# Recurrent stage of a hybrid decoder step: bank of the last head's modulation rows, order of the first key copies, place of a logarithm

### What is the reference?

```
mod  = silu(c) @ w_ada + b_ada                      # six modulation vectors
hn   = rmsnorm(x) * (1 + sc1) + sh1
q, k, v, xl, gl = split(hn @ w_in)                  # 8 heads of 128, then 1024 + 1024 channels
prompt:  z = q k^T * SCALE + bias;  lm = where(mask, log_sigmoid(-z), 0)
         w = exp(log_sigmoid(z) + reversed_cumsum(lm) - lm);  o = w @ v
sample:  the same on the 8 new rows, then over 8 pages of 128 cached keys and
         values for each sequence, last page first
xc   = causal_conv4(xl)                             # recurrent group, 8 blocks
r, i = sigmoid(xc @ w_a + b_a), sigmoid(xc @ w_x + b_x)
a    = exp(-8 * r * softplus(-lambda));  h = scan(a, sqrt(1 - a^2) * i * xc)
lru  = h * gelu(gl)
x    = x + gt1 * (concat(attn, lru) @ w_out)
x    = x + gt2 * ConvFFN(rmsnorm(x) * (1 + sc2) + sh2)
```

### What was edited?

1. The rows of the last head's modulation are turned into PSUM bank 3 and no longer into bank 4. TensorE does so after the wait for `rq_taken`, and waits for VectorE to have taken them (`mod_taken`) behind the block that follows the scores, no longer ahead of the scores.
2. ScalarE's short chain on lambda (`c8`: Abs, Exp, Ln, Relu) moves from behind the last head's output to the chain on the self scores, whose steps it shares.
3. ScalarE copies the left halves of the first two pages ahead of the Gelu of the first block, and that of the third ahead of the rounding of a weight block (`hi(u, 7)`). VectorE copies the right halves of the first three ahead of its `lo(u, 7)`.
4. The logarithm of the pages' softplus is split off and runs one point later, in the second turn behind the copy of point 1.

```diff
@@ TensorE @@
             pe.wait_ge(sem("sample_taken"), NH - 1)
-            turn_mod(mod_rows_q, 5, 4, 7 + NH)
             pe.wait_ge(sem("rq_taken"), NH)
-            pe.wait_ge(sem("mod_taken"), 8 + NH)
+            turn_mod(mod_rows_q, 5, 3, 7 + NH)
             scores(NH)
             lru_block(0, 1)
+            pe.wait_ge(sem("mod_taken"), 8 + NH)
             turn_kv(NH)
@@ ScalarE @@
                 ch.link(act.activation(psp[:], psp[:], ACT.Exp, scale=-1.0))
+
+            def log_pages():
                 act.activation(psp[:], psp[:], ACT.Ln, bias=1.0).then_inc(sem("lz_pages"), 1)
...
             act.wait_ge(sem("self_z"), 1)
+            lam = vec[:, V_LAM:V_LAM + NL]
+            ch.step(act.activation(c8[:, 0, :], lam, ACT.Abs))
             ch.link(act.activation(wsl, zsf, ACT.Abs))
+            ch.step(act.activation(c8[:, 0, :], c8[:, 0, :], ACT.Exp, scale=-1.0))
             ch.link(act.activation(wsl, wsl, ACT.Exp, scale=-1.0))
             act.activation(wsl, wsl, ACT.Ln, bias=1.0).then_inc(sem("self_exp"), 1)
+            ch.link(act.activation(c8[:, 0, :], c8[:, 0, :], ACT.Ln, bias=1.0))
+            act.activation(c8[:, 1, :], lam, ACT.Relu, scale=-1.0).then_inc(sem("c8_parts"), 1)
             hi(u, 6)
...
             take_o(NH)
-            lam = vec[:, V_LAM:V_LAM + NL]
-            ch.link(act.activation(c8[:, 0, :], lam, ACT.Abs))
-            ch.link(act.activation(c8[:, 0, :], c8[:, 0, :], ACT.Exp, scale=-1.0))
-            ch.link(act.activation(c8[:, 0, :], c8[:, 0, :], ACT.Ln, bias=1.0))
-            act.activation(c8[:, 1, :], lam, ACT.Relu, scale=-1.0).then_inc(sem("c8_parts"), 1)
+            take_left(0, 0)
+            take_left(0, 1)
             act.wait_ge(sem("v_stored"), 16 * NH)
...
             take_gl(0)
+            take_left(0, 2)
             hi(u, 7)
 
-            for p in range(16):
+            for p in range(3, 16):
                 take_left(0, p)
...
                         softplus_pages(s)
+                    if s is not None and p == (9 if s else 1):
+                        log_pages()
@@ VectorE @@
-            take_mod(5, M_QKV + 35, 4, 7 + NH)
+            take_mod(5, M_QKV + 35, 3, 7 + NH)
...
             dve.wait_ge(sem("c8_ready"), 1)
+            for p in range(3):
+                take_right(0, p)
             lo(u, 7)
-
-            for p in range(16):
+            for p in range(3, 16):
                 take_right(0, p)
```

### What did one profiled run look like?

The page is one execution under the profiler, slowest core; times in us unless marked ns, Lnnn a source line. Parts: engine busy times, 40 slices in busy tenths (PEclk is TensorE's granted clock), DMA queues, the critical chain, the costliest instruction groups (busy, mean ns, idle before and its releaser), DMA issues.

```text
span 2962.5 us, 60832 instructions
## 1 busy us (share of the span) xinstructions
PE 2849.8 (96%) x24051; PEld 2710.0 (91%) x24051; DVE 1775.0 (60%) x2771; ACT 1208.2 (41%) x1472; POOL 290.5 (10%) x544
## 2 busy tenths in 40 slices
PE   5899999989999999689999999999999999999999
PEld 2689999868888899689999999999999999999999
DVE  3433433544444423688888888888888755555553
ACT  3255555545444311454444444444444422222222
POOL 0000000121222000011111111111111000000000
PEclk8999999999999999899999999999999999999999
DMA  9996556367677777243333333333333633333323
GB/s 329 316 264 168 162 165 169 101 198 232 208 228 225 212 218 206 59 117 98 116 110 98 115 110 98 115 109 99 115 109 100 209 107 104 109 104 109 104 83 106
DMA packets 608980, 444.51 MB, mean 150 GB/s; under 512 B 14569, under 2 KB 556127, under 8 KB 607469
## 3 DMA queue, kind: packets, MB, share of 16 engines
q1 hardware_dynamic: 583874, 357.68, 41.1%
q0 software_dynamic: 23904, 84.15, 8.9%
q10 hardware_dynamic: 1044, 0.43, 0.1%
HBM read 408.14 MB, written 34.06 MB: 149 GB/s over the span
## 4 chain that ended last, share of the span: by engine, by line
PE 87%; DVE 4%; DMA 4%; ACT 3%; issue 1%; SPq 0%; ACTq 0%; DVEq 0%; POOLq 0%
PE ps L740 42%; PE ps L1170 36%; PE ps L756 2%; DMA xr<-in_w_ada_dram 1%; DMA wide_act<-in_w_ada_dram 1%; PE ps L967 1%; PE ps L982 1%; DMA ada_o<-in_w_ada_dram 1%; PE ps L848 1%; PE ps L820 1%; PE ps L971 1%; ACT w_hi L1275 1%; PE ps L882 1%; PE ps L1015 1%; PE ps L764 0%
## 5 line engine op out<-in xcount | busy, mean ns | idle before, releaser
L1170 PE MATMUL ps<-ops,w_hi 128*128 128x288 f32 x4608 | 921.5, 296 | 1.0 <-DVE w_lo L2206 1.0
L1170 PEld LDWEIGHTS ps<-ops,w_hi 128*128 128x128 f32 x4608 | 742.3, 189 | 1.4 <-DVE w_lo L2206 1.4
L1170 PE MATMUL ps<-ops,w_lo 128*128 128x288 f32 x2304 | 679.6, 295 | 0.0
L1806 DVE TENSOR_TENSOR w_lo<-raw,w_hi 128x1024 fp32r<-128x1024 f32 x240 | 293.5, 1225 | 633.0 <-ACT w_hi L1275 632.0
L740 PE MATMUL ps<-gs,w_hi 128*128 128x288 f32 x3072 | 533.9, 296 | 0.0
L1275 ACT ACTIVATE w_hi<-raw 128x1024 fp32r<-128x1024 f32 x240 | 253.3, 1057 | 659.2 <-PE ps L740 640.7
L740 PEld LDWEIGHTS ps<-gs,w_hi 128*128 128x128 f32 x3072 | 452.2, 189 | 0.0
L1170 PEld LDWEIGHTS ps<-ops,w_lo 128*128 128x128 f32 x2304 | 437.7, 190 | 0.0
L740 PE MATMUL ps<-act_hi,w_hi 128*128 128x288 f32 x1792 | 402.8, 306 | 4.0 <-DVE act_lo L2178 2.7
L740 PE MATMUL ps<-act_hi,w_lo 128*128 128x288 f32 x1792 | 384.8, 296 | 0.0
L740 PE MATMUL ps<-act_lo,w_hi 128*128 128x288 f32 x1792 | 384.6, 296 | 0.0
(11 more groups left out here) (372 smaller groups left out, 3169.9 us busy)
## 6 DMA issues: line engine op xcount, KB each, us to landing
raw<-in_w_up_dram SPq DMA_DIRECT2D x120, 512.0 KB, 4.3
raw<-in_w_down_dram SPq DMA_DIRECT2D x128, 384.0 KB, 3.3
raw<-in_w_in_dram SPq DMA_DIRECT2D x80, 512.0 KB, 5.4
ada_q<-in_w_ada_dram SPq DMA_DIRECT2D x80, 512.0 KB, 5.5
page<-in_cache_k_dram POOLq DMA_DIRECT2D x64, 512.0 KB, 4.6
page<-in_cache_v_dram POOLq DMA_DIRECT2D x64, 512.0 KB, 4.7
ada_o<-in_w_ada_dram SPq DMA_DIRECT2D x48, 512.0 KB, 6.5
ax<-in_w_up_dram SPq DMA_DIRECT2D x48, 512.0 KB, 5.1
```

Of the source, the lines that this page charges most:

```text
L1170: mm = pe.matmul(ps[:, bank, 0:HALF], w[slot][:, kk, :], moving(i, kk, low), start=i not in ADDED and kk == 0 and w is w_hi and not low, s ...
L1806: dve.tensor_tensor(w_lo[s][:], raw[s][:], w_hi[s][:].bitcast(F32), ALU.subtract).then_inc(lo_done, 1)
```

### What were the times without the change?

| | |
|---|---|
| median of 3 runs | 2966.27 us (2963.0 to 2967.12) |
| the profiled execution: time, span | 2964.49 us, 2962.5 us |
| TensorE busy | 2849.8 us, 96% of the span |
| VectorE busy | 1775.0 us, 60% |
| ScalarE busy | 1208.2 us, 41% |
| GpSimd busy | 290.5 us, 10% |
| mean granted TensorE clock | 0.984 |

### Faster or slower?

New time over old: 0.9977, so close to no change.

The changed kernel takes 2957.78 us in the median (2953.09 to 2965.82, 9 runs), the kernel before 2966.8 us (2963.0 to 2967.6, 9 runs beside it). The ratio of the two is 0.9977, 95% interval 0.9968 to 0.9985. On 2966.8 us that is 6.8 us less, between 4.5 and 9.5; the medians alone lie 9.0 us apart.

What follows compares the result with a forecast made beforehand. The prediction took TensorE to bound the kernel, held up by the order of work on ScalarE and VectorE. Its terms, 1.5 + 1.2 - 0.4 + 5.5 = 7.8 us less, gave 2958.5 us, range 2953.5 to 2963.5.

Steps and rivals of the forecast that it cites:

- The scores could start 1.5 us sooner: Last head's scores: with the modulation rows in another bank they start when the key rows are ready, 1.5 us less.
- Half of 2.5 us for the clock: Last head's scores: a shorter gap may keep the clock up, worth some 2.5 us; half counted, 1.2 us less.
- 0.4 us for the lambda chain ahead of the self softplus: Self scores: two lambda steps of 0.20 us each now precede the self softplus TensorE waits for, 0.4 us more.
- The third page scored 6 us earlier: First key pages: with three copies first, the third page is scored near 597 instead of 603.16, some 6 us earlier.
- From there the pace is that of copies and page loads as before: Pages after the third: pace unchanged, since a load is issued when a page is turned; 5.5 us expected to stay.
- page loads that set the pace: Key pages: earlier scores only meet longer page waits, leaving added 0.4 us and fallen clock; about 2968 us, slower chance 0.04.
- Nothing for the later logarithm: Behind the first pages: a score starts about 2.3 us earlier, but the first gate comes no earlier; no gain counted.

### Why was the prediction right in its sum, and where its steps missed?

The cause of the faster kernel is that TensorE waits less between the last head and the second recurrent turn, for two reasons. It no longer waits for the modulation rows ahead of the last head's scores, and the copies of the first key pages no longer stand behind other work of ScalarE and VectorE. With the modulation bank and its wait changed alone the kernel took 2962.14 us beside 2965.82 (ratio 0.9990, 0.9982 to 0.9999), with the lambda chain and the page copies moved alone 2960.3 us (ratio 0.9983, 0.9974 to 0.9991). Which of the two gives more is not settled by these intervals.

The forecast was 2958.5 us, 7.8 us less by its sum. Measured were 2957.78 us, and 6.8 us less by the ratio (4.5 to 9.5). One profile of each kernel, from the turn of the modulation rows to the seventh recurrent block, gives 6.43 us. By the forecast 2.3 us of gain were to come ahead of the first page, 5.5 from the pages and nothing behind them; the profile has 2.57, 2.92 and 0.90. What comes after, some 290 us of recurrent turns, took 291.74 us before and 291.70 after. That they agree so well is chance, as the same turns took 291.70 to 293.29 us over all eight kernels.

**The scores could start 1.5 us sooner: right.** Their wait fell from 2.69 to 1.18 us, and what released them is now the key rows. The bank change is what permits that: VectorE now reads the modulation rows out of a bank that the scores do not write. The Trainium skill, "PSUM — Partial Sum Buffer", section "PSUM bank collisions raise a hardware error", states that TensorE writing and VectorE reading one bank and quadrant at once raises an error even at disjoint columns, so that in one bank the wait has to stand. No run here let the two meet in one bank.

**Half of 2.5 us for the clock: either all or little, and a loss behind it was left out.** The forecast counted 1.2 us, half of what the scores could win at the higher clock. They took 4.61 us before. After the same 1.18 us gap they took 2.42 us in the changed kernel and with the bank changed alone, but 4.11 to 4.12 us in three other kernels with the same bank change. So half was a fair mean (the five gained 1.2 us on average), and the 2.42 us in this profile is luck. Behind the scores the granted clock was lower than before, over the stretch from the sums to the first page 0.82 in place of 0.90. The windows of the kernel before, from the modulation rows to the sums and from there to the first page (columns: stretch, length, busy us of TensorE, weight load, VectorE, ScalarE and GpSimd, granted clock, DMA share, GB/s):

```profile
549.54:572.99 23.45, 20.69 (x129) 18.15 (x127) 11.20 (x19) 12.25 (x15) 3.33 (x6) 0.85 0.32 105
572.99:590.83 17.84, 14.63 (x111) 12.38 (x111) 13.29 (x34) 7.95 (x10) 1.08 (x4) 0.90 0.31 83
```

and of the changed kernel:

```profile
553.87:573.46 19.59, 18.18 (x128) 16.62 (x127) 11.20 (x19) 12.15 (x16) 3.31 (x6) 1.00 0.39 127
573.46:592.59 19.13, 15.74 (x111) 12.89 (x111) 13.71 (x37) 8.41 (x12) 1.06 (x4) 0.82 0.29 78
```

3.86 us were gained in the first, 1.29 lost again in the second. That loss is not the price of the clock kept in the scores. In the three kernels whose scores ran slowly the first stretch took 21.28 to 21.30 us and the second 19.37 to 19.45, also at 0.82; in the two kernels with the lambda chain moved but without the bank change the second took 18.03 and 18.07 us at 0.91. So up to the first page the change gained 2.57 us in the profile of the changed kernel and 0.55 to 0.62 us in the three others. Why the clock is lower there with the bank change is open.

**0.4 us for the lambda chain ahead of the self softplus: 0.2.** From the sums to the self sums 5.48 us became 5.67 or 5.68 in every kernel with the chain moved. The two added steps last 0.2 us each but overlap with the next: the first starts at 572.17 us, the step behind it at 572.27. Where the chain stood before it cost ten times that. A table load of 1.28 us and its four steps held ScalarE ahead of the first copy, and moving it alone cut the first score's wait from 3.61 to 1.52 us. ScalarE in the kernel before, from the first page's turn to its first copy:

```profile
590.67 0.20 ACT L1561 ACTIVATE c<-vec 128x8 f32<-128x8 f32 x1
590.90 0.21 ACT L1562 ACTIVATE c<-c 128x8 f32<-128x8 f32 x1
591.12 1.28 ACT L1563 ACT_TABLE_LOAD   x1
592.42 0.21 ACT L1563 ACTIVATE c<-c 128x8 f32<-128x8 f32 x1
592.66 0.21 ACT L1564 ACTIVATE c<-vec 128x8 f32<-128x8 f32 x1
592.88 1.28 ACT L1492 ACT_TABLE_LOAD   x1
594.18 0.65 ACT L1492 ACTIVATE gg<-ps 128x576 f32<-128x576 f32 x1
594.73 1.05 ACT L1275 ACTIVATE w_hi<-raw 128x1024 fp32r<-128x1024 f32 x1
595.67 0.59 ACT L1527 ACTIVATE kt<-ps 128x512 f32<-128x512 f32 x1
```

At its new place the loads are those of the self softplus, and one is saved. The Trainium skill, "ScalarE: Activation LUTs", section "What ACT_TABLE_LOAD costs", gives about 1283 ns for the load, which the rows confirm, and about 1380 ns of drain for each switch. That second part does not show here: in the kernel before the step ahead of the load ends at 591.11 us, the load runs from 591.12 to 592.40, and the logarithm starts at 592.42.

**The third page scored 6 us earlier: 7.2.** 12.33 us from the first page turned became 5.09 or 5.10, in every kernel with the copies first.

**"From there the pace is that of copies and page loads as before": this step failed.** It was to keep 5.5 us. TensorE turns and scores a page in 1.6 us, which asks for 512 KB in 1.6 us, 328 GB/s. Before, TensorE took 12.33 us up to the third page's score, and the DMA engines moved 137 GB/s in that time. Now the ninth page, asked for at 600.22 us, is turned only at 608.29, after 2.57 us of wait:

```profile
600.22 0.53 POOL L2560 DMA_DIRECT2D page<-in_cache_k_dram  x1 [1.23 <-PE ps L971]
```

The loads of the changed kernel, with the stretch from 600 to 608 us in two parts (columns as above):

```profile
600.00:604.00 4.00, 3.62 (x56) 2.62 (x56) 1.99 (x4) 1.19 (x2) 1.09 (x3) 1.00 0.95 288
604.00:608.00 4.00, 1.67 (x24) 1.23 (x24) 0.69 (x1) 0.60 (x1) 1.02 (x2) 1.00 1.03 393
```

In the second part the DMA engines' busy share is 1.03 while TensorE is busy 1.67 of 4 us. The waits for pages rose from 1.3 to 4.1 us, and behind the longest of them the clock was down (0.61 from 608 to 612 us). From the third to the 16th page 21.72 us became 26.04. With twelve of these 16 pages halved the same stretch took 20.20 us and had no wait for a page, and the kernel took 2954.13 us. So it is the pages' bytes. A weight block of 512 KB is loaded beside them, from 599.57 us on. Whether it has a share in the waits up to 608.29 us is not shown, since no run made it smaller; the wait of 1.12 us at 620.64 came long after it had landed. From the first page to the 16th 2.9 us were kept in the profile of the changed kernel, 4.3 to 5.3 in the three others with the copies first and full pages. The forecast had named page loads that set the pace as its way to a slower kernel. That came true in part: they took back 4.3 of 7.2 us in this profile, and 2.0 to 2.9 in the three others.

**Nothing for the later logarithm: no gain is shown.** The score came earlier and waited 1.10 us in place of 3.32, but TensorE then waited 2.66 us for ScalarE's first gate, as the forecast had it. In the profile the stretch from the 16th page to the score behind the second gate's product took 11.64 us in place of 12.54, and 12.49 with the logarithm put back. But another execution with the later logarithm took 12.36 us there. With the logarithm put back the kernel took 2959.8 us (ratio 0.9981, 0.9972 to 0.9990), which cannot be told from the whole change.

So the waits at the head were foreseen rightly, and the page loads' price and the clock behind the scores were not. That the total came so near is in part luck. In the profile 2.57 us ahead of the first page needed the scores at the higher clock, and a second execution with the same instructions, at the lower one, gained 4.20 us in place of 6.43.

### What carries over to other kernels?

A copy that waits in an in-order engine's program costs as much as all that stands ahead of it, so put first what the busiest engine waits for, and small chains with a table load where their tables are loaded anyway. When that frees a stream of loads, work out the new demand (here 512 KB in 1.6 us) against what the queues moved before: of the 7.2 us gained at its head 2.0 to 4.3 us were given back behind it. Align two traces at a point ahead of the change, since here the stretch itself began up to 4.5 us apart.

### What did the hardware show?

The same gap of 1.18 us ahead of the same instructions left the clock up in two kernels (scores 2.42 us, granted clock 1.00 from the modulation rows to the sums) and down in three (4.11 to 4.12 us, 0.92). Two of those three had the same program up to there as the changed kernel, so what such a gap gives differs from execution to execution. The nine times of the changed kernel spread from 2953.1 to 2965.8 us, against 2963.0 to 2967.6 us of the kernel before beside it; but a later set of 23 executions of the kernel before spread from 2960.1 to 2973.2 us, so a wider spread is not shown as an effect of the change.

The DMA engines moved 393 GB/s from 604 to 608 us, with a busy share of 1.03, where pages and one weight block were loaded together; the mean from the turn of the first page to the score of the 16th was 254 GB/s.
